# The last norm of an encoder layer: row pairs loaded in four parts, every last product on VectorE

**Profile.** How to read it: one execution, slowest core, us unless ns; L and a number is a source line. 1 busy time by engine, 2 the same in 40 slices (tenths; PEclk the granted TensorE clock), 3 DMA queues, 4 the chain that set the end, 5 groups by cost and what they waited for, 6 DMA issues and landing times.

```text
span 864.2 us, 10856 instructions
## 1 busy us (share of the span) xinstructions
PE 765.3 (89%) x3884; PEld 591.1 (68%) x3884; DVE 475.4 (55%) x664; ACT 334.0 (39%) x519; POOL 276.3 (32%) x274
## 2 busy tenths in 40 slices
PE   4999999999999998999992699999999999999500
PEld 3877888998677777888882477776667777667300
DVE  5337122211456565635447477677777767777177
ACT  5520000001356676412221455555554554554032
POOL 0000000000277864421012235444444544452146
PEclk9999999998999999999995699999999999999855
DMA  8813010219910101136229469999999999993195
GB/s 314 300 44 97 1 49 7 86 49 122 242 38 26 34 30 61 62 106 266 88 86 377 149 227 362 378 365 367 371 351 354 356 374 353 367 364 127 51 394 207
DMA packets 47744, 172.88 MB, mean 200 GB/s; under 512 B 11714, under 2 KB 22227, under 8 KB 39124
## 3 DMA queue, kind: packets, MB, share of 16 engines
q1 hardware_dynamic: 38484, 155.51, 50.0%
q0 software_dynamic: 9216, 16.80, 5.4%
HBM read 161.52 MB, written 27.54 MB: 219 GB/s over the span
## 4 chain that ended last, share of the span: by engine, by line
PE 86%; DVE 5%; DMA 3%; issue 2%; ACT 2%; POOL 0%; SPq 0%; POOLq 0%; ACTq 0%; DVEq 0%
PE bank L368 17%; PE bank L369 17%; PE bank L370 17%; PE bank L1523 13%; PE bank L1383 5%; PE bank L1485 3%; PE bank L1364 3%; PE bank L1356 2%; PE bank L1333 2%; PE bank L1452 1%; DVE fin L1126 1%; DMA y_pair<-y_rows 1%; PE bank L1306 1%; PE bank L1508 1%; PE bank L1444 1%
## 5 line engine op out<-in xcount | busy, mean ns | idle before, releaser
L1081 DVE TENSOR_TENSOR gu_lo<-gu_raw,gu_hi 128x2048 fp32r<-128x2048 f32 x64 | 146.2, 2287 | 53.3 <-ACT gu_hi L728 53.2
L1168 POOL TENSOR_TENSOR bm<-mask,bias_g 128x384 f32<-128x384 f32 x64 | 57.8, 929 | 210.3 <-DMA mask<-c_mask 180.1
L728 ACT ACTIVATE gu_hi<-gu_raw 128x2048 fp32r<-128x2048 f32 x64 | 122.3, 1914 | 0.0
L368 PE MATMUL bank<-gu_hi,xgT_hi 128*128 128x512 f32 x256 | 116.5, 455 | 4.0 <-DVE xgT_lo L1087 4.0
L1523 PE MATMUL bank<-dn_raw,hidT 128*128 128x512 f32 x256 | 115.2, 593 | 1.3 <-DVE y_sb L1095 1.3
L370 PE MATMUL bank<-gu_hi,xgT_lo 128*128 128x512 f32 x256 | 102.1, 399 | 0.0
L369 PE MATMUL bank<-gu_lo,xgT_hi 128*128 128x512 f32 x256 | 102.1, 399 | 0.0
L1216 POOL TENSOR_TENSOR idx_y<-slot_all,zero_i 128x1 uint32<-128x1 uint32 x32 | 59.2, 1849 | 83.7 <-DVE y_sb L1095 83.7
L1523 PEld LDWEIGHTS bank<-dn_raw,hidT 128*128 128x128 f32 x256 | 46.2, 190 | 47.5 <-issue 47.4
L368 PE MATMUL bank<-xT_hi,w_hi 128*128 128x512 f32 x160 | 64.2, 401 | 11.8 <-DVE w_lo L848 11.8
L369 PE MATMUL bank<-xT_lo,w_hi 128*128 128x512 f32 x160 | 63.3, 396 | 0.0
(11 more groups left out here) (210 smaller groups left out, 1435.0 us busy)
## 6 DMA issues: line engine op xcount, KB each, us to landing
gu_raw<-w_gu SPq DMA_DIRECT2D x32, 2048.0 KB, 14.4
dn_raw<-w_dn SPq DMA_DIRECT2D x32, 1024.0 KB, 8.9
y_pair<-y_rows SPq DMA_DIRECT2D x8, 1024.0 KB, 13.5
w_raw<-w_in SPq DMA_DIRECT2D x6, 1024.0 KB, 5.7
xT_raw<-xT SPq DMA_DIRECT2D x8, 512.0 KB, 8.7
x_in<-x SPq DMA_DIRECT2D x8, 512.0 KB, 12.4
vk<-v_rows SPq DMA_DIRECT2D x32, 128.0 KB, 16.3
wo_raw<-w_out SPq DMA_DIRECT2D x16, 256.0 KB, 2.9
```

The lines of the kernel that those rows point to most:

```text
L368: pe.matmul(dst, hi, rhi, start=first, stop=False)
L728: act.activation(gu_hi[h_at][:, 4 * j:4 * j + 4, :], gu_raw[r][:, 4 * j:4 * j + 4, :], ACT.Copy).then_inc(gu_hi_set, 1)
L1081: dve.tensor_tensor(gu_lo[r][:, 4 * j:4 * j + 4, :], gu_raw[r][:, 4 * j:4 * j + 4, :], gu_hi[h_at][:, 4 * j:4 * j + 4, :].bitcast(f32), AL ...
L1168: pool.tensor_tensor(bm[:, m % 3, :].rearrange("p (r w) -> p r w", w=KC), mask[:, q, :].rearrange("p (r w) -> p r w", w=KC), view, ALU.sub ...
```

**Starting point.**

| | us |
|---|---|
| the profiled execution's time / its span | 866.4 / 864.2 |
| last scatter issued on the chain | 815.00 |
| first row pairs issued, first product starts | 819.26, 824.59 |
| loads to landing, least / median / most | 5.3 / 13.5 / 19.0 |
| eight load issues on SyncE, each, least / median / most | 0.397 / 0.613 / 3.137 |
| VectorE / ScalarE / GpSimd busy, 818 to 864.2 | 32.50 / 12.31 / 23.31 |
| the store of the last tile and the end | 859.98 to 864.2 |

**Task.**

```python
h = x + hybrid_mixer(rmsnorm(x, norm_mix), ...)
out = rmsnorm(h + hierarchical_moe(rmsnorm(h, norm_moe), ...), norm_final)

def rmsnorm(x, g):
    return x * lax.rsqrt(jnp.mean(x * x, axis=-1, keepdims=True) + 1e-6) * g
```

**Modification.** ScalarE's square gets a scale of 1/sqrt(1024), so that its sum is the mean. VectorE adds EPS to it, between its two weighted sums of the next tile, and GpSimd makes only the power. VectorE makes the last product of all eight tiles. The pair load of a tile becomes four loads of 256 KB, one for each of the two rows and each half of the partitions, and `g_fin` is loaded after tile 0 instead of tile 1.

```diff
             for t in range(NT):
-                sp.dma_start(y_pair[:, t, :, :], y_rows[:, t, :, :]).then_inc(yp_loaded[t], 16)
-                if t == 1:
+                for k in range(2):
+                    for rows in (slice(0, P // 2), slice(P // 2, P)):
+                        sp.dma_start(y_pair[rows, t, k, :], y_rows[rows, t, k, :]).then_inc(yp_loaded[t], 16)
+                if t == 0:
                     sp.dma_start(g_fin[:], ...).then_inc(gfin_in, 16)
...
-            def e_scale(t):
-
-                act.wait_ge(e_rs, t + 1)
-                act.activation(o_fin[:, t, :], fin[:, t % 3, :], ACT.Copy, scale=ss_e[:, t:t + 1]).then_inc(e_scaled, 1)
-
...
-                act.activation(junk_f[:], fin[:, t % 3, :], ACT.Square, accum_out=ss_e[:, t:t + 1]).then_inc(e_sq, 1)
-                if t - 1 in BY_POOL:
-                    e_scale(t - 1)
+                act.activation(junk_f[:], fin[:, t % 3, :], ACT.Square, scale=D ** -0.5, accum_out=ss_e[:, t:t + 1]).then_inc(e_sq, 1)
...
             for t in range(NT + 2):
                 if t < NT:
-                    if t - 3 in BY_POOL:
-                        dve.wait_ge(e_scaled, BY_POOL.index(t - 3) + 1)
-                    elif t >= 3:
-                        wait_finished(dve, t - 3)
-                    dve.wait_ge(yp_loaded[t], 32)
+                    if t >= 3:
+                        dve.wait_ge(e_set, t - 2)
+                    dve.wait_ge(yp_loaded[t], 16 + 64)
                     dve.scalar_tensor_tensor(fin[:, t % 3, :], y_pair[:, t, 0, :], mix_w[:, 0, t:t + 1], h[:, t, :], ALU.mult, ALU.add).then_inc(e_one, 1)
+                if 0 < t <= NT:
+                    dve.wait_ge(e_sq, t)
+                    dve.tensor_scalar(ss_e[:, t - 1:t], ss_e[:, t - 1:t], EPS, None, ALU.add).then_inc(e_mid, 1)
+                if t < NT:
                     dve.wait_ge(e_one, t + 1)
                     dve.scalar_tensor_tensor(fin[:, t % 3, :], y_pair[:, t, 1, :], mix_w[:, 1, t:t + 1], fin[:, t % 3, :], ALU.mult, ALU.add).then_inc(e_two, 1)
-                if t >= 2 and t - 2 not in BY_POOL:
+                if t >= 2:
                     u = t - 2
                     dve.wait_ge(e_rs, u + 1)
-                    if u == 1:
+                    if u == 0:
                         dve.wait_ge(gfin_in, 16)
                     dve.scalar_tensor_tensor(o_fin[:, u, :], fin[:, u % 3, :], ss_e[:, u:u + 1], g_fin[:], ALU.mult, ALU.mult).then_inc(e_set, 1)
...
             for t in range(NT):
-                rms(ss_e[:, t:t + 1], e_sq, t + 1, e_rs, D)
-                if t - 1 in BY_POOL:
-                    if t == 1:
-                        pool.wait_ge(gfin_in, 16)
-                    pool.wait_ge(e_scaled, BY_POOL.index(t - 1) + 1)
-                    pool.tensor_tensor(o_fin[:, t - 1, :], o_fin[:, t - 1, :], g_fin[:], ALU.mult).then_inc(e_pool, 1)
+                pool.wait_ge(e_mid, t + 1)
+                pool.tensor_tensor(ss_e[:, t:t + 1], ss_e[:, t:t + 1], half_neg[:, 0:1], ALU.pow).then_inc(e_rs, 1)
```

More of the change, by code:

```diff
@@ L311, in build @@
         gfin_in, e_one, e_two, e_sq, e_rs, e_set = (sem(n) for n in ("gfin_in", "e_one", "e_two", "e_sq", "e_rs", "e_set"))
-        e_scaled, e_pool = sem("e_scaled"), sem("e_pool")
+        e_mid = sem("e_mid")
         out_stored = sem("out_stored")
@@ L351, in build @@
         M = len(QT) * HEADS
[L353 to L360, removed]
         def wait_pT(eng, m):
@@ L580, in _ @@
             for t in range(NT):
-                sp.dma_start(y_pair[:, t, :, :], y_rows[:, t, :, :]).then_inc(yp_loaded[t], 16)
-                if t == 1:
+                for k in range(2):
+                    for rows in (slice(0, P // 2), slice(P // 2, P)):
+                        sp.dma_start(y_pair[rows, t, k, :], y_rows[rows, t, k, :]).then_inc(yp_loaded[t], 16)
+                if t == 0:
                     sp.dma_start(g_fin[:], io["norm_final"].rearrange("(o n) -> o n", o=1).partition_broadcast(P).rearrange("p o n -> p (o n)")).then_inc(gfin_in, 16)
             for t in range(NT):
-                wait_finished(sp, t)
+                sp.wait_ge(e_set, t + 1)
                 sp.dma_start(out_rows[:, t, :], o_fin[:, t, :]).then_inc(out_stored, 16)
```

**Predicted.** VectorE's work was taken to bound the tail from 831.58 us on. A gain of 0.75 us there and 0.3 us from earlier loads, about 1.05 us off 866.36, gave 865.3 us, range 863.8 to 866.9.

**After the run.** Run time went up by 0.66%.

The changed kernel takes 871.49 us, the median of six runs (869.36 to 872.45), beside 865.78 us for the kernel before in the same comparison. The ratio is 1.0066, 95% interval 1.0053 to 1.0079: slower by about 5.7 us. The profiled execution has a span of 869.8 us beside 864.2, so the difference stands in the traces as well.

What follows compares the result with a forecast made beforehand.

Steps and rivals of the forecast that it cites:

- The loads in four parts carry the same bytes: Pair loads: the same bytes in four parts, in order, may complete the third tile earlier; 0.3 us taken as gain.
- From 831.58 VectorE waits for no load, so the loads have some slack: Tail behind the third tile: VectorE runs product after product, so its work counts and loads have slack, of no stated size.
- VectorE's own work: From 831.58 us to the last product's end: VectorE's need falls from 28.4 to 27.65 us, a gain of 0.75 us.
- The idle time of VectorE in front of the last product: Before the last product: about 0.4 us idle for GpSimd's power of 0.55 us, partly hidden beside tile 6's product.
- The strongest way to slower: Loads: 64-partition parts below 415 GB/s, or 33 issues holding SyncE, make VectorE wait; about 869 us, chance of slower 0.11.

**Why the prediction was wrong.**

The forecast was 865.3 us, between 863.8 and 866.9; the changed kernel took 871.49 us. The main cause of the measured outcome: each of the four loads of a tile writes partitions 0 to 63 or 64 to 127, and such loads move 229 to 238 GB/s where loads of 1 MB over all 128 partitions move 410 or more. A tile's 1.05 MB then take about 4.5 us instead of 2.6, longer than the 3.84 us in which VectorE works a tile off, and the tail becomes bound by its loads. Two runs bracket it: with only the load put back to one transfer a tile the kernel took 863.41 us, and with only the four loads put into the kernel before it took 872.33 us, against 865.26 us. With the same loads over even and odd partitions the rate was 411 GB/s and the time 865.84 us; with loads of the same size over all 128 partitions (half of a row's columns each) it was 388 to 395 GB/s and 865.42 us. So the rate hangs on which partitions a load writes.

The even and odd loads also read every second row in HBM instead of 64 consecutive rows, and no run changes that alone. The trace of the changed kernel speaks against it as the cause: its loads of `x` read 128 rows of 4 KB that follow each other in HBM, write all 128 partitions, and move 410 GB/s:

```profile
24.00:28.00 4.00, 4.00 (x19) 3.31 (x18) 1.14 (x4) 3.62 (x7) 0.00 (x0) 1.00 1.03 410
```

- **"The loads in four parts carry the same bytes"**, and may even complete the third tile 0.3 us earlier. This is the step that failed: the sum took the full rate for the parts and 0.3 us off for them. The bytes were the same, the rate was not, and the third tile's first product started at 836.09 us instead of 831.58, 4.5 us later, although the first load was issued 0.74 us earlier (818.52 for 819.26). The last tile's started 7.74 us later (858.64 for 850.90), as the five tiles between took 22.55 us instead of 19.32. The remainder to the end was 2.1 us shorter (869.8 - 858.64 = 11.2 beside 864.2 - 850.90 = 13.3), and 7.7 - 2.1 is the 5.6 us between the spans.
- **"From 831.58 VectorE waits for no load, so the loads have some slack".** True of the kernel before and of the changed kernel with whole loads. But the slack was not put into numbers. Behind the third tile, 3.84 us for a tile on VectorE against 2.6 us for its load at 410 GB/s keep pace down to 1.05 MB / 3.84 us = 273 GB/s; the measured 229 to 238 lie below it. And in front of the third tile there was no slack: VectorE stood idle for 1.83 us in front of it until its load landed, so any lower rate starts the rest later.
- **VectorE's own work: 6.1 us of stretching go, three products and seven small additions come, a gain of 0.75 us.** The mechanism was right, the size too small. With whole loads all the rest of the change made the kernel 1.85 us faster (863.41 for 865.26), and in the traces the last product started 2.66 us earlier. From the third tile's first product to the end of the last product VectorE needed 26.08 us (831.24 to 857.32), where the prediction had 27.65 and the kernel before 28.40. The term that was mis-sized is the cost of a tile: 3 x 1.31 plus 0.15 for the addition is 4.08 us, and the trace shows 3.84, three times 1.28. The 0.15 us addition overlaps the product ahead of it (it starts at 836.28, the product that began at 835.08 lasts until 836.36), so it costs nothing in the sum.
- **The idle time of VectorE in front of the last product, 0.4 us.** Measured 0.44, in the changed kernel and with whole loads.
- **The strongest way to slower** named 64-partition parts below full rate, with 869 us and a chance of slower of 0.11. The way was the right one; it was priced too low by 2.5 us and given too little weight. The only loads over 64 partitions in the kernel before are eight of 16 KB each (`w_bd`), too few bytes for its trace to show a rate for that shape. But earlier in that kernel there are loads over fewer neighbouring partitions, and their rows carry the warning: the loads of `bias_g`, over 16 partitions each, run at 121 GB/s and those of `vk`, over 32 each, at 239 GB/s, both with the DMA engines fully occupied (the windows are of the kernel before; its packets in `vk` hold 2 KB, and over 128 partitions packets of 2 KB moved 388 to 395):

```profile
206.00:210.00 4.00, 4.00 (x22) 3.25 (x22) 0.17 (x1) 0.00 (x0) 0.00 (x0) 0.86 1.05 121
...
230.00:234.00 4.00, 3.44 (x17) 1.79 (x15) 2.70 (x5) 1.26 (x2) 0.00 (x0) 1.00 1.08 239
```

The Trainium skill, "SBUF — State Buffer", section "Door 1: The DMA port swizzle", says that partitions 0 to 63 reach only the 8 even ones of 16 ports and 64 to 127 the 8 odd ones, and gives about 218 GB/s as the rate that 0 to 63 approach; the traces agree in kind, with 229 to 238 GB/s. The same page, "Can I just issue two DMAs to hit both halves?", says that transfers to the two halves serialize, with a gain of 6% from issuing both; 1.05 MB in 4.5 us is 233 GB/s, 7% above 218. By the formula under "Door 1" even and odd partitions each reach all 16 ports, and the run with them shows 411 GB/s. The section on two DMAs says that the only way to hit all 16 ports is one transfer spanning all 128 partitions. With 64 even or 64 odd partitions for each transfer the rate was the full one all the same, and here the measurement decides: a transfer need not write all 128 partitions for it.

One reading trap stands in the chain of waits of the changed kernel. It goes through the issues on SyncE up to the last load and only then into the transfer:

```profile
838.08 0.60 SPq L574
838.67 0.04 issue
838.72 19.83 DMA y_pair<-y_rows
...
858.64 1.28 DVE fin L1110
```

This looks as if the 32 issues were to blame. But a load that needs 19.8 us from issue to landing stood in a queue; had the issues been the limit, the landing would follow soon. With even and odd partitions the issues take as long (0.60 us each, median) and the median from issue to landing is 5.5 us instead of 12.3. There the issues delay the start of the tail: the first product comes 7.8 us after the first issue instead of 5.3 with whole loads, and 2.05 us of these 2.5 are the longer issues of the first tile (2.45 for 0.40). That is most of the 2.4 us by which that kernel stays behind the one with whole loads (865.84 beside 863.41).

**What to carry to other kernels.**

When a transfer is cut, cut it along the free dimension (the elements within a partition) or interleave the partitions, and keep every part spread over the whole partition range; here the lower and the upper half one after the other cost nearly half of the rate (230 for 415 GB/s) even with both in flight. Read the DMA share together with the GB/s: a share of 1.0 says only that the engines are occupied, not that they move what they can. And cutting a load bought nothing here, where the consumer waits for all of its parts: four issues of 0.6 us stand ahead of the first tile instead of one of 0.4. Before a new shape of transfer goes into a sum, look for the GB/s of the nearest shape that the kernel already has.

**What the runs showed of the hardware.**

- Loads over 64 neighbouring partitions: 229 to 238 GB/s at a DMA share of 1.02 to 1.05. Over 32 neighbouring partitions: 239 GB/s at 1.08; over 16: 121 GB/s at 1.05. Over 64 even or odd partitions with the same sizes as the first: 407 to 419 GB/s at 1.01 to 1.03. Over 128 partitions in packets of 2 KB: 387 to 397 GB/s at 1.05 to 1.06.
- A GpSimd product over 1024 columns of about 3 us stretches a VectorE product from 1.28 us to 3.24 to 3.38 us (2.14 once, in the kernel before with the four loads). The Trainium skill, "SBUF — State Buffer", section "Who interferes with whom", says that a VectorE instruction with two inputs in SBUF contends with a GpSimd instruction that reads SBUF; the trace of the kernel before agrees, with 2.0 to 2.1 us more each time, and without the GpSimd products all 24 take 1.27 to 1.29.
- Products that follow each other on VectorE start 1.19 to 1.33 us apart with a duration of 1.28, and a 128x1 addition of 0.15 us between two of them adds nothing (1.32 us from start to start with it, 1.32 in the kernel before without it).
- An issue on SyncE took 0.60 us for 64 partitions in 4 KB packets, 0.49 us for 128 partitions in 2 KB packets (medians), 0.40 us for the first load of 1 MB. At one issue of 256 KB every 0.64 us SyncE feeds about 410 GB/s, just the full rate. If smaller parts take as long to issue, they would be bound by it; this is an estimate from these numbers and was not run.
